# Selected attention on VectorE: the removal of finished dense units moved behind a step's copy of the meta keys and its logits

## The chip, the cores and the metric

One core of one Trainium2 chip runs the whole program. The metric is the device time of one execution in microseconds (us); the times given are medians over several runs. Engines are called by their names: TensorE multiplies matrices, VectorE, ScalarE and GpSimd work on vectors, and SyncE issues the loads of weights.

## What is computed

The reference is a network of two blocks of two layers each on 512 tokens of 1024 features, in float32; the first block has 16 meta tokens ahead of them. The change sits in its first layer, whose mixer has two halves. One half is a gated linear attention (GLA). The other is a selected attention (DSA) of 8 heads: an index score picks 128 keys for each query, and the softmax runs over those alone. Cut to what matters:

```python
_, idx = lax.top_k(score, topk)
logits = jnp.einsum('bqhd,bqkhd->bhqk', qb, kg).astype(jnp.float32) * dh ** -0.5
logits = jnp.where(ok[:, None], logits + bias, NEG_INF)
p = jax.nn.softmax(logits, axis=-1)
oa = jnp.einsum('bhqk,bqkhd->bqhd', p, vg) * silu(ag)
return jnp.concatenate([oa, ob], axis=-1) @ w_out     # ob: the GLA half
```

## The kernel before, in words

The kernel works on all keys under a mask rather than on gathered ones: the bias and the mask of a tile are added by GpSimd (line 2700, into a double buffer `bm`), and VectorE adds them to the scores.

**The steps of the selected attention.** The stage runs 40 steps i, over 5 tiles of queries (the 16 meta tokens, then four tiles of 128) and 8 heads. A step is spread over four engines, each with its own order written out by hand:

- TensorE (`soft_pe`, line 1037): `turn(i)` transposes the exponentials of step i (lines 1072 for the meta keys, 1075 for the others); in every second step `scores` computes the scores of the steps i+2 and i+3 (line 1054) and `values` multiplies by the values for the steps i-2 and i-1 (line 1093); one step after a tile ends, `spread` transposes the tile's factors (line 1108); last comes `fill(i)`, some k-steps of dense matrix products that have nothing to do with the softmax (line 686).
- VectorE (`soft_dve`, line 1127): `between(i)`, then `meta_out(i)`, which copies the transposed meta keys out of PSUM (line 1159), then `logits(i+2)`, which turns scores and bias into logits and their maximum (line 1142). At steps with i % 8 == 1 (from 9 on) `weigh` and `gated` finish the tile before (lines 1178 and 1190).
- ScalarE (`soft_act`, line 1214): the exponentials of step i (line 1228), the copy of the turned probabilities of step i-1 (line 1237), and the upper halves of coming weights (`split_high`, line 639).
- GpSimd: the masked bias `bm` of a step (line 2700), and after the steps 9, 13, 17 and 23 the lower halves of coming weights (`split_low`, line 667).

**The dense units.** The fills compute twelve units: four of the gate `ag` and then the eight of the output projection of the GLA half (`out_gla`, 128 features times 528 tokens each). How many k-steps each step takes is a list, `DSA_KSTEPS` (line 1794). A finished unit is removed from PSUM on VectorE by `dsa_evict_dve` (line 1807): for `out_gla` one addition into the residual H (line 1815). All eight `out_gla` units use the same two PSUM banks, 5 and 6 (line 165), and `unit_steps` (line 720) lets the first k-step of a unit wait until the unit before it has been removed from them (`wait_slot`, line 669). By the list, the eight units end in the fills of the steps 7, 9, 11, 13, 16, 20, 24 and 28, and `dsa_between` (line 1829) removes each one step later, in the steps 8, 10, 12, 14, 17, 21, 25 and 29. The next unit begins in the fill of that same step, except after the last one.

```python
DSA_KSTEPS = [8, 8, 4, 4, 4, 4, 2, 2] + [2] * 7 + [1] * 14 + [0] * 11
add("out_gla", "w_out_ab", 0, D // 2, D // 2, 0, D, "D", "W", [5] * 8)

def dsa_between(eng, i):          # VectorE's part
    for n, end in enumerate(DSA_ENDS):
        if end == i - 1:
            dsa_evict_dve(eng, n)
```

In a `Soft` object, `meta` says whether there are meta keys, and `skip` is 8 times that: 8 here. The second block's attention uses the same `soft_dve` with `meta` False.

Of the kernel before, what the change touches and what calls it, by code (L numbers as in the profile page):

```python
# [47 lines left out]
def token_tile(t):  # L48

    return (0, META) if t == 0 else (META + P * (t - 1), P)  # L50
# [211 lines left out]
def program(nc, inp, const_in, buckets_in, out, bias_line):  # L262
# [3 lines left out]
    def S(name):  # L266

        if name not in sems:
            sems[name] = ctx.enter_context(nc.semaphore(name))
        return sems[name]  # L270
# [190 lines left out]
    def halves(ap, width):  # L461
        return ap.rearrange("p (a b) -> p a b", a=2) if len(ap.shape) == 2 else ap
# [479 lines left out]
    def step(eng, ins):  # L942

        key = "dve_step" if eng is dve_e[0] else "act_step" if eng is act_e[0] else "pool_step"
        chain[key] = chain.get(key, 0) + 1
        ins.then_inc(S(key), 1)
        eng.wait_ge(S(key), chain[key])
# [26 lines left out]
    def gate_low(dve, tag, i, tile0, tile, off=0):  # L974
        c0, n = token_tile(tile)
        c0 -= off
        t4 = tmp[:, i % 2, 0:4 * n].rearrange("p (q c) -> p q c", q=4)
        hi, lo = mixparts[tag](tile0)
        dve.wait_ge(S(tag + "_mix_high"), i + 1)
        nc.vector.tensor_tensor(lo[:, :, c0:c0 + n], t4, hi[:, :, c0:c0 + n].bitcast(F32), ALU.subtract).then_inc(S(tag + "_mix_low"), 1)  # L980
# [146 lines left out]
    def soft_dve(dve, A, ready):  # L1127
        tg = A.tag
        ready(dve)
        N = len(A.steps)  # L1130

        def logits(i):
            t, h = A.steps[i]
            c0, n = token_tile(t)
            w = A.width(t)
            dve.wait_ge(S(tg + "_scores"), i + 1)
            if i >= 2:
                dve.wait_ge(S(tg + "_probs_turned"), i - 1)
            b = A.bias(dve, i, t, h, n, w)
            s0 = A.score_bank(i)  # L1140
            if A.negated:
                nc.vector.tensor_tensor_reduce(out=A.lg[0:n, i % 2, 0:w], in0=A.flat(i)[0:n, 0:w], in1=b, scale=A.scale(t, n, h), scalar=BIG,
                                               op0=ALU.add, op1=ALU.min, accum_out=A.mx[0:n, i % 2, :]).then_inc(S(tg + "_logits"), 1)
                return
            if A.parts(i) == 1:
                o, z = A.lg[0:n, i % 2, 0:w], ps[0:n, s0, 0:w]
            else:
                o, z, b = halves(A.lg[0:n, i % 2, 0:w], w), ps[0:n, s0:s0 + 2, 0:w // 2], halves(b, w)
            nc.vector.scalar_tensor_tensor(out=o, in0=z, scalar=A.scale(t, n, h), in1=b, op0=ALU.mult, op1=ALU.add).then_inc(S(tg + "_logits"), 1)
            dve.wait_ge(S(tg + "_logits"), i + 1)  # L1150
            nc.vector.tensor_reduce(A.mx[0:n, i % 2, :], A.lg[0:n, i % 2, 0:w], AX.X, ALU.max, negate=True).then_inc(S(tg + "_max"), 1)

        def meta_out(i):
            t, h = A.steps[i]
            c0, n = token_tile(t)
            dve.wait_ge(S(tg + "_probs_turned"), i + 1)
            if A.probs_free(i) > 0:
                dve.wait_ge(S(tg + "_values"), A.probs_free(i))
            nc.vector.tensor_copy(A.probs(i)[0:META, 4 * P:4 * P + n], ps[0:META, A.meta_at, 0:n]).then_inc(S(tg + "_meta_out"), 1)

        def invert(ti):
            c0, n = A.tail_slots(ti)
            dve.wait_ge(S(tg + "_exp"), HEADS * ti + HEADS)
            r = A.mx[0:n, A.sums(ti):A.sums(ti) + HEADS, :]
            step(dve, nc.vector.reciprocal(r, r))
            nc.vector.tensor_copy(A.factors[0:n, :].rearrange("p (h e) -> p h e", h=HEADS), r.broadcast_to([n, HEADS, HD])).then_inc(S(tg + "_recip"), 1)

        def weigh(ti):

            c0, n = A.tail_slots(ti)  # L1170
            dve.wait_ge(S(tg + "_spread"), ti + 1)
            w4 = A.weighed[:, 0:4 * n].rearrange("p (q c) -> p q c", q=4)
            s4 = ps[:, A.spread_at, :].rearrange("p (q c) -> p q c", q=4)[:, :, 0:n]
            if A.gate is None:
                ins = nc.vector.tensor_copy(w4, s4)
            else:
                A.gate_ready(dve)
                ins = nc.vector.tensor_tensor(w4, s4, A.gate[:, :, c0:c0 + n], ALU.mult)
            ins.then_inc(S(tg + "_weighed"), 1)

        def gated(ti):
            c0, n = A.tail_slots(ti)
            dve.wait_ge(S(tg + "_weighed"), ti + 1)
            dve.wait_ge(S(tg + "_values"), HEADS * ti + HEADS)
            if ti >= 2:
                dve.wait_ge(S(tg + "_mix_low"), ti - 1)
            w4 = A.weighed[:, 0:4 * n].rearrange("p (q c) -> p q c", q=4)
            s4 = ps[:, A.out_at[ti % 2], :].rearrange("p (q c) -> p q c", q=4)[:, :, 0:n]
            t4 = tmp[:, ti % 2, 0:4 * n].rearrange("p (q c) -> p q c", q=4)
            nc.vector.tensor_tensor(t4, s4, w4, ALU.mult).then_inc(S(tg + "_gated"), 1)  # L1190
        logits(0)
        logits(1)
        for i in range(N):
            ti = i // HEADS - 1
            if ti >= 0 and i % HEADS == 0:
                invert(ti)
            if A.between:
                A.between(dve, i)
            if A.meta:
                meta_out(i)  # L1200
            if i + 2 < N:
                logits(i + 2)
            if ti >= 0 and i % HEADS == 1:
                weigh(ti)
                gated(ti)
            if ti >= 0 and i % HEADS == 3:
                gate_low(dve, tg, ti, A.tile0, A.tiles[ti], A.off)
        ti = len(A.tiles) - 1
        invert(ti)
        weigh(ti)  # L1210
        gated(ti)
        gate_low(dve, tg, ti, A.tile0, A.tiles[ti], A.off)
# [410 lines left out]
    def second_dve(dve):  # L1623
# [35 lines left out]
        step(dve, nc.vector.tensor_scalar(qroot[:, :, :], qroot[:, :, :], -1.0, None, ALU.mult))  # L1659
        out_pool_dve(dve, 3)  # L1660
        soft_dve(dve, mla, lambda e: None)
        out_tail_dve(dve, M_OUT, False, "ffn1")
        ffn_dve(dve, 1)
# [1107 lines left out]
    def _(dve):  # L2771
# [45 lines left out]
        dsa.rounds = rounds  # L2817
        step(dve, nc.vector.memset(pt_first[:, :, 4 * P:5 * P], 0.0))
        soft_dve(dve, dsa, lambda e: e.wait_ge(S("side_in"), 32))
        out_tail_dve(dve, OG + 4, True, "cd")  # L2820
        late_scale_dve(dve, "cd")
# [151 lines left out]
```

## Time and profile before

| what | us |
|---|---|
| median of 3 runs | 2463.92 |
| lowest, highest of them | 2463.84, 2463.97 |
| the profiled execution | 2464.6 |
| its span, first to last instruction | 2462.7 |
| TensorE busy in it | 2426.4 |

The profiled execution is 0.7 us above the median, and its span leaves out 1.9 us around the instructions. The mean granted clock of TensorE was 0.999 of its full speed. Timelines give the start of an instruction in us from the start of the span, its duration, engine, line, operation and tiles; in square brackets stands how long the engine had been idle before it and who released it. Instructions of one kind that follow each other are merged (x4). Ends of TensorE's matmuls are modelled.

### The profile page before, as it was taken

The numbers are of one execution on the slowest core, as the hardware profiler recorded it, in microseconds if no ns is written. First come the engines' busy times: TensorE is split into PE (matmuls) and PEld (weight loads), VectorE is DVE, ScalarE is ACT, GpSimd is POOL, SyncE is SP. The second block draws the span as 40 slices with busy tenths as digits, with TensorE's granted clock in tenths as the row PEclk, the third lists the DMA queues.
The fourth block names the chain that finished last, engine by engine and source line by source line (L and its number), as shares of the span: only waits on it lengthen the run. The fifth ranks groups of instructions, "written<-read, shape, count | busy, mean of one in ns | idle before, by whom it ended". The sixth has DMA issues, their size and how long they took to land.

```text
span 2462.7 us, 33271 instructions
## 1 busy us (share of the span) xinstructions
PE 2426.4 (99%) x13275; PEld 2021.9 (82%) x13275; DVE 1261.1 (51%) x2234; ACT 1028.9 (42%) x1661; POOL 1325.0 (54%) x1010
## 2 busy tenths in 40 slices
PE   8999989999999999999999999999999999999999
PEld 7899878876688888887788888888888888888887
DVE  5676455155575544556563535563525543644443
ACT  4433453256663333436652434442424322533332
POOL 4233444412266767533276767576766544667673
PEclk9999999999999999999999999999999999999999
DMA  4223113210133232322133332333332333232322
GB/s 139 69 70 96 44 36 121 76 45 27 52 102 119 86 120 86 102 64 67 48 99 103 103 103 87 104 104 100 99 107 86 103 103 100 73 118 86 120 86 86
DMA packets 216451, 217.79 MB, mean 88 GB/s; under 512 B 10679, under 2 KB 213170, under 8 KB 216298
## 3 DMA queue, kind: packets, MB, share of 16 engines
q1 hardware_dynamic: 216096, 215.61, 27.6%
q8 instruction: 106, 1.74, 0.3%
q14 instruction: 47, 0.39, 0.0%
q10 hardware_dynamic: 202, 0.06, 0.0%
HBM read 213.53 MB, written 2.12 MB: 88 GB/s over the span
## 4 chain that ended last, share of the span: by engine, by line
PE 94%; DVE 2%; ACT 2%; issue 1%; POOL 0%; DMA 0%; SPq 0%; DVEq 0%; ACTq 0%; POOLq 0%
PE ps L693 58%; PE ps L556 10%; PE ps L686 6%; PE ps L560 5%; PE ps L696 5%; PE ps L690 2%; PE ps L1054 1%; PE ps L1093 1%; PE ps L1075 1%; PE ps L2403 1%; PE ps L2464 1%; PE ps L1898 1%; PE ps L715 0%; ACT wh L639 0%; PE ps L2269 0%
## 5 line engine op out<-in xcount | busy, mean ns | idle before, releaser
L667 POOL TENSOR_TENSOR wl<-raw,wh 128x512 fp32r<-128x512 f32 (+1 forms) x650 | 861.3, 1356 | 1048.6 <-ACT wh L639 1017.3
L693 PE MATMUL ps<-N,wh 128*128 128x512 f32 x2208 | 683.8, 391 | 0.0
L693 PEld LDWEIGHTS ps<-N,wh 128*128 128x128 f32 x2208 | 410.5, 187 | 87.5 <-issue 2.9
L639 ACT ACTIVATE wh<-raw 128x2048 fp32r<-128x2048 f32 (+4 forms) x181 | 309.3, 1709 | 413.0 <-PE ps L693 324.1
L693 PE MATMUL ps<-N,wl 128*128 128x512 f32 (+1 forms) x1104 | 429.6, 389 | 0.0
L693 PE MATMUL ps<-GH,wh 128*128 128x512 f32 x824 | 323.1, 392 | 0.0
L693 PE MATMUL ps<-GH,wl 128*128 128x512 f32 x824 | 320.7, 389 | 0.0
L693 PE MATMUL ps<-GL,wh 128*128 128x512 f32 x824 | 320.7, 389 | 0.0
L693 PEld LDWEIGHTS ps<-N,wl 128*128 128x128 f32 (+1 forms) x1104 | 206.6, 187 | 44.2
L1352 DVE SCALAR_TENSOR_TENSOR H<-ps,H 128x512 f32<-128x512 f32 x96 | 66.4, 691 | 298.0 <-PE ps L693 297.9
L693 PEld LDWEIGHTS ps<-GH,wh 128*128 128x128 f32 x824 | 154.7, 188 | 32.9 <-issue 1.0
L693 PEld LDWEIGHTS ps<-GH,wl 128*128 128x128 f32 x824 | 154.7, 188 | 32.1
L693 PEld LDWEIGHTS ps<-GL,wh 128*128 128x128 f32 x824 | 154.7, 188 | 31.5
L538 POOL TENSOR_TENSOR wl<-raw,wh 128x512 fp32r<-128x512 f32 x108 | 148.9, 1395 | 36.5 <-ACT wh L533 36.5
L538 POOL TENSOR_TENSOR swl<-ssum,swh 128x512 fp32r<-128x512 f32 x108 | 137.8, 1307 | 10.3 <-ACT swh L533 10.3
L577 DVE TENSOR_TENSOR ps<-ps,xs 128x256 f32<-128x256 f32 x252 | 101.2, 428 | 59.7 <-PE ps L560 57.2
L1339 DVE TENSOR_TENSOR GL<-ps,GH 128x512 fp32r<-128x512 f32 x88 | 60.9, 692 | 136.7 <-ACT GH L1280 136.7
L533 ACT ACTIVATE wh<-raw 128x512 fp32r<-128x512 f32 x108 | 63.6, 621 | 157.6 <-PE ps L560 76.8
L1280 ACT ACTIVATE GH<-ps 128x512 fp32r<-128x512 f32 x88 | 52.5, 596 | 141.2 <-DVE ps L1337 141.2
L571 ACT ACTIVATE xs<-ps 128x512 f32<-128x512 f32 x108 | 64.4, 597 | 106.1 <-PE ps L560 106.1
L696 PE MATMUL ps<-wh,NH 128*128 128x256 f32 (+1 forms) x320 | 91.0, 284 | 0.2 <-ACT dv L2076 0.2
L696 PE MATMUL ps<-wl,NH 128*128 128x256 f32 (+1 forms) x320 | 89.7, 280 | 0.0
(472 smaller groups left out, 4529.9 us busy)
## 6 DMA issues: line engine op xcount, KB each, us to landing
raw<-in_ffn_w_gate SPq DMA_DIRECT2D x44, 1024.0 KB, 5.3
raw<-in_ffn_w_up SPq DMA_DIRECT2D x44, 1024.0 KB, 5.3
raw<-in_ffn_w_down SPq DMA_DIRECT2D x32, 1024.0 KB, 5.1
raw<-in_w_in_ab SPq DMA_DIRECT2D x15, 1024.0 KB, 5.5
raw<-in_w_in_cd SPq DMA_DIRECT2D x14, 1024.0 KB, 5.0
raw<-in_ffn_w_down SPq DMA_DIRECT2D x16, 768.0 KB, 4.9
raw<-in_c_w_in SPq DMA_DIRECT2D x12, 1024.0 KB, 5.0
raw<-in_w_out_ab SPq DMA_DIRECT2D x8, 512.0 KB, 3.4
```

What stands on the lines that cost most here:

```text
L533: nc.scalar.activation(seven_left(b, name, wh, swh), seven_full(b, name), ACT.Copy).then_inc(S("weights_high"), 1)
L538: nc.gpsimd.tensor_tensor(seven_left(b, name, wl, swl), seven_full(b, name), seven_left(b, name, wh, swh).bitcast(F32), ALU.subtract).then ...
L556: nc.tensor.matmul(o.rearrange("p (a b) -> p a b", a=2) if right[0] == "B" else o, seven_left(b, left, wh, swh)[:, k, :], seven_both(right ...
L560: last = nc.tensor.matmul(o[:, 0:QN], seven_left(b, left, wl, swl)[:, k, :], seven_high_part(right, k), start=False, stop=k == QT - 1, ski ...
L571: nc.scalar.activation(xs[x][:, :], ps[:, bank, :], ACT.Copy).then_inc(S("gate_copy"), 1)
L577: add = lambda o, x, y: nc.vector.tensor_tensor(o, x, y, ALU.add)
L639: nc.scalar.activation(wh[:, b % 2, 0:k, 0:w], raw[:, b % 2, 0:k, 0:w], ACT.Copy).then_inc(S("weights_high"), 1)
L667: nc.gpsimd.tensor_tensor(wl[:, b % 2, ks, 0:w], raw[:, b % 2, ks, 0:w], wh[:, b % 2, ks, 0:w].bitcast(F32), ALU.subtract).then_inc(S("wei ...
L686: last = nc.tensor.matmul(ps[0:m1 - m0, bank + h, 0:T // 2], w[:, s, k, m0:m1], x(k)[:, h * (T // 2):(h + 1) * (T // 2)], start=start, sto ...
L693: last = nc.tensor.matmul(ps[0:m1 - m0, bank, 0:SEQ], w[:, s, k, m0:m1], x(k), start=start, stop=stop)
L696: last = nc.tensor.matmul(ps[0:n_tok, bank, 0:total], x(k)[:, c0:c0 + n_tok], w[:, s, k, 0:total], start=start, stop=stop)
L1352: nc.vector.scalar_tensor_tensor(out=H[:, m, META:T], in0=ps[:, bank_of(u), :], scalar=0.5, in1=H[:, m, META:T], op0=ALU.mult, op1=ALU.add ...
```

## The change

In `soft_dve`, the call of `between` goes behind `meta_out(i)` and `logits(i + 2)` for every step from `skip` on, where there are meta keys. For the steps 0 to 7, and for an attention without meta keys, the order stays.

```diff
             if ti >= 0 and i % HEADS == 0:
                 invert(ti)
-            if A.between:
+            first = not A.meta or i < A.skip
+            if A.between and first:
                 A.between(dve, i)
             if A.meta:
                 meta_out(i)
             if i + 2 < N:
                 logits(i + 2)
+            if A.between and not first:
+                A.between(dve, i)
             if ti >= 0 and i % HEADS == 1:
                 weigh(ti)
                 gated(ti)
```

## Rows read from the trace of the kernel before

**Rows 1.** The chain of waits of the whole program: shares by engine.

```profile
PE 94%; DVE 2%; ACT 2%; issue 1%; POOL 0%; DMA 0%; SPq 0%; DVEq 0%; ACTq 0%; POOLq 0%
```

**Rows 2.** Busy time in one stretch, steps 8 to 30 (A:B, length, engines, clock, DMA).

```profile
278.00:331.00 53.00, 48.36 (x411) 38.37 (x410) 25.50 (x87) 24.59 (x74) 29.97 (x32) 1.00 0.13 41
```

**Rows 3.** Timeline of TensorE and VectorE, step 21 and the turn of step 24.

```profile
308.56 0.27 PE L1072 MATMUL ps<-K,lg 128*16 128x128 f32 x1
308.76 0.71 DVE L1815 TENSOR_TENSOR H<-ps,H 128x528 f32<-128x528 f32 x1 [1.28 <-PE ps L686]
309.38 0.27 DVE L1159 COPY pt<-ps 16x128 f32<-16x128 f32 x1
309.52 0.51 PE L686 MATMUL ps<-MH,wh 128*128 128x264 f32 x2 [0.47 <-DVE H L1815]
309.58 0.42 DVE L1142 CUSTOM_DVE_ANT_0 lg<-ps,bm_first 128x272 f32<-128x272 f32 x1
...
315.02 0.28 PE L1072 MATMUL ps<-K,lg 128*16 128x128 f32 x1 [0.43 <-ACT lg L1228]
```

**Rows 4.** Timeline of VectorE, the removal and the logits of step 8.

```profile
278.38 0.71 DVE L1815 TENSOR_TENSOR H<-ps,H 128x528 f32<-128x528 f32 x1 [0.55 <-PE ps L686]
...
280.83 0.31 DVE L1142 CUSTOM_DVE_ANT_0 lg<-ps,bm_first 128x144 f32<-128x144 f32 x1 [1.56 <-POOL bm_first L2700]
```

**Rows 5.** Timeline of TensorE: the fill of step 8 and the spread of step 9.

```profile
279.16 0.51 PE L686 MATMUL ps<-MH,wh 128*128 128x264 f32 x2
...
281.57 0.39 PE L1108 MATMUL ps<-K,factors 16*128 16x16 f32 x4 [0.46 <-DVE pt L1159]
```

**Rows 6.** Timeline of GpSimd ahead of the bias of step 10.

```profile
277.48 2.73 POOL L667 TENSOR_TENSOR wl<-raw,wh 128x512 fp32r<-128x512 f32 x2 [12.57 <-ACT wh L639]
```

**Rows 7.** Timeline of TensorE and VectorE: scores and fill of step 10; logits and fill of step 14.

```profile
283.77 0.52 PE L1054 MATMUL ps<-akT,aqT 64*128 64x144 f32 x4
...
284.80 0.51 PE L686 MATMUL ps<-MH,wh 128*128 128x264 f32 x2
...
293.72 0.44 DVE L1142 CUSTOM_DVE_ANT_0 lg<-ps,bm_first 128x272 f32<-128x272 f32 x1
...
294.20 0.51 PE L686 MATMUL ps<-MH,wh 128*128 128x264 f32 x2
```

**Rows 8.** Timeline of TensorE, ScalarE and VectorE, step 17 and the turn of step 18.

```profile
299.22 0.27 PE L1072 MATMUL ps<-K,lg 128*16 128x128 f32 x1
...
299.75 0.38 ACT L1237 ACTIVATE pt<-ps 128x256 f32<-128x256 f32 x1 [0.75 <-PE ps L1075]
...
300.84 0.50 PE L686 MATMUL ps<-MH,wh 128*128 128x264 f32 x2
...
301.12 0.69 DVE L1178 TENSOR_TENSOR weighed<-ps,agT 128x512 f32<-128x512 f32 x1 [0.45 <-PE ps L1108]
...
302.07 0.27 PE L1072 MATMUL ps<-K,lg 128*16 128x128 f32 x1 [0.24 <-DVE weighed L1178]
```

**Rows 9.** Timeline of ScalarE, VectorE and TensorE, step 25 and the turn of step 26.

```profile
318.71 0.49 ACT L1237 ACTIVATE pt<-ps 128x384 f32<-128x384 f32 x1 [0.84 <-PE ps L1075]
...
319.69 0.49 PE L686 MATMUL ps<-MH,wh 128*128 128x264 f32 x2
319.98 0.69 DVE L1178 TENSOR_TENSOR weighed<-ps,agT 128x512 f32<-128x512 f32 x1 [0.32 <-PE ps L1108]
...
320.93 0.27 PE L1072 MATMUL ps<-K,lg 128*16 128x128 f32 x1 [0.26 <-DVE weighed L1178]
```

**Rows 10.** Timeline of TensorE: the turn of step 30, after the last removal.

```profile
330.59 0.28 PE L1072 MATMUL ps<-K,lg 128*16 128x128 f32 x1 [1.38 <-ACT lg L1228]
```

**Rows 11.** Busy time and granted clock in stretches here and in a later stage.

```profile
329.00:332.40 3.40, 2.02 (x16) 1.15 (x16) 1.47 (x5) 2.90 (x7) 1.31 (x1) 1.00 0.00 0
538.00:541.00 3.00, 1.32 (x7) 0.74 (x6) 2.27 (x3) 1.94 (x5) 3.00 (x3) 1.00 0.00 0
541.00:545.00 4.00, 4.00 (x12) 3.32 (x13) 4.00 (x7) 1.91 (x3) 2.71 (x2) 0.57 0.03 8
```

## The prediction

> **What bounds the kernel now.** I read the chain of waits first. TensorE carries 94% of it [rows 1], so the change counts only where it makes TensorE wait or spares it a wait. The busy times by stretch come next: the eight moved removals lie in the steps 8 to 29, between 278 and 331 us, and there TensorE works 48.36 of 53.00 us [rows 2]. All the idle time that the change could win back is 53.00 - 48.36 = 4.64 us. Last I read the timelines of the four engines step by step. The row to see is the fill of step 21: TensorE has been idle for 0.47 us, and what released it is VectorE's removal (L1815), which ended at 308.76 + 0.71 = 309.47 [rows 3]. TensorE thus needs the two banks back in the very step in which VectorE empties them. In the other steps the removal ends just in time: at step 8 at 278.38 + 0.71 = 279.09, and the fill starts at 279.16 [rows 4, 5].
>
> **The change, part by part.** Nothing is added or taken away; no DMA moves, and no queue of SyncE or GpSimd is passed. In eight steps the removal now stands behind one copy and one logits instruction. In front of it come two waits, for the turn and for the scores with their bias; behind it in TensorE's order stands the fill of the same step, and everything after it. From the removal's start to the start of the fill it takes 309.52 - 308.76 = 0.76 us [rows 3]; its slot on VectorE is 309.38 - 308.76 = 0.62 us, and a copy's is 309.58 - 309.38 = 0.20 us. For logits I take the duration as their slot.
>
> Step 8. The logits of step 10 wait for the masked bias, which GpSimd gives out only after two pieces of coming weights (277.48 + 2.73 us, then the first bias) [rows 6]. They start at 280.83 and take 0.31, so the next instruction can go at 281.14 [rows 4]. That next one is now the removal: the fill starts at 281.14 + 0.76 = 281.90 in place of 279.16 [rows 5], **2.74 us** later. GpSimd's start does not hang on anything that the change moves. TensorE's next wait, 0.46 us for the copy of step 9 [rows 5], does not take this up, since the turn that this copy needs stands behind the fill in TensorE's own order: it comes later by as much.
>
> Steps 10 and 12. At step 10 the scores end at 283.77 + 0.52 = 284.29; logits 0.31, then 0.76: the fill starts at 285.36 in place of 284.80 [rows 4, 7], **0.56 us** later. Step 12 has the same distance from scores to fill and is counted the same: **0.56 us**.
>
> Step 14. The logits, one tile wider, already start at 293.72, as the scores arrive; 0.44 + 0.76 gives 294.92 in place of 294.20 [rows 7]: **0.72 us**.
>
> Step 17. The turn lands 299.75 - 299.22 = 0.53 us after its start, and the copy can then go. With 0.20 + 0.42 for copy and logits the removal starts at 300.37 and the fill at 301.13 in place of 300.84 [rows 3, 8], 0.29 late. Behind it TensorE waits 0.24 us anyway, for the weighing, and that can start at 300.37 + 0.62 = 300.99 in place of 301.12 [rows 8]. So the turn of step 18 moves by something between -0.13 and +0.05 us. I take **0**.
>
> Step 21. The copy could go at 308.56 + 0.53 = 309.09, the removal at 309.09 + 0.20 + 0.42 = 309.71, the fill at 310.47 in place of 309.52 [rows 3]: 0.95 late. The turn of step 24 then waited 0.43 us, for exponentials whose bias hangs on the unit that ended before this stall [rows 3]; this takes up 0.43. **0.52 us** stay.
>
> Step 25. Copy at 318.71; logits 0.55, as they took 0.31 at one tile and 0.42 to 0.44 at two [rows 3, 4, 7]: removal at 319.46, fill at 320.22 in place of 319.69, 0.53 late, of which 0.26 was a wait; the weighing goes from 319.98 to 320.08 [rows 9]. Net between +0.10 and +0.27; I take **0.1**, as the weighing ends that wait last.
>
> Step 29. No unit follows. TensorE is idle 1.38 us there, for ScalarE [rows 10], and the removal is done within it: **0**. Without this cover it would cost up to 0.76.
>
> The earlier logits win nothing beyond that: outside the steps 17, 24 and 25 the exponentials have no wait of TensorE behind them that the fills would not set first.
>
> Sum: 2.74 + 0.56 + 0.56 + 0.72 + 0 + 0.52 + 0.1 = **5.2 us** (4.7 with the logits' slots 0.07 shorter and step 25 at nothing, 5.6 with the upper ends). Later stages hang on TensorE [rows 1] and move along.
>
> **The granted clock.** At step 8 TensorE now does next to nothing for 2.7 us. The trace before has one such lull, in a later stage: between 538 and 541 us TensorE was busy 1.32 of 3.00 us, and from there to 545 the granted clock was 0.57 on average, that is 1.2 GHz for most of it, at a cost of (1 - 0.57) x 4.00 = 1.72 us of dense work [rows 11]. In 329 to 332.4, with 2.02 busy of 3.40, the clock stayed at 1.00, that is 2.4 GHz [rows 11]. The new stall is emptier than either, so it is nearest to the lull that cost. I count **1.4 us**: 0.43 x (4.00 - 0.46), since the wait of step 9 costs nothing at a lower clock, gives 1.5, and a part of the slow stretch may run out within the stall. The ends are 0 and 1.72. The Trainium skill, on the page "TensorE: Matmul & The Clock Gate", section "HAM oscillation — how this bites in real kernels", says that waits between bursts of matmuls send the array back to its half clock, so that each burst starts cold. The case it tells has longer waits than this stall; read so, the clock would hold and the sum stay at 5.2.
>
> Together 5.2 + 1.4 = 6.6 us. The working is on the profiled execution (2464.6 us, span 2462.7), which would come to 2471.2; against the median of the runs, 2463.92, it gives **2470.5 us**.
>
> **The rivals.**
> 1. The clock holds: 2463.92 + 5.2 = 2469.1 us. For it speaks that 1.38 us of idleness at once did not lower it [rows 10, 11]; against it, that the lull before 541 had no idle stretch as long as this stall.
> 2. The bias arrives earlier at step 8 than GpSimd's rows say, or the fill overtakes it: then step 8 costs like step 10, 0.56, and the sum is 5.2 - 2.18 = 3.0: 2466.9 us. Against it speaks that GpSimd's pieces start before step 8 [rows 4, 6].
> 3. Not slower: TensorE does not need the banks so soon, and the earlier copy and logits shorten its waits on the softmax. The point that decides is the fill: if it starts before the removal ends, the eight delays above vanish, and what remains is a gain of at most 0.6 us in each of the steps 9, 17 and 25, bounded in all by the 4.64 us of idle time: 2459.3 to 2463.9 us. The wait on L1815 in rows 3 speaks against it.
> 4. The change does nothing, were all removals in steps below 8. They are not: the rows of L1815 lie in the steps 8 to 29 [rows 3, 4]. This has no chance worth naming.
> 5. The stalls lower the clock more than once, by another 1.7 us: 2472.2 us.
>
> **How the numbers follow.** Forecast 0.50; rival 1 0.33; rival 2 0.07; rival 3 0.04; rival 5 0.06. The range runs from 2467.9 to 2472.0: the forecast with the clock's price between 0.9 and 1.72 and the sum between 4.7 and 5.6, and the whole of rival 1; rivals 2 and 3 and most of 5 lie outside. What a measurement of this kernel can tell from no change is about 0.2%, 4.9 us. The forecast and rival 5 lie above it, and rival 1 lies on it (4.7 to 5.6; about 0.6 of it above): slower 0.50 + 0.06 + 0.20 = 0.76. Same: 0.13 of rival 1, 0.07 and 0.03, rounded 0.22. Faster 0.02, as even the whole idle time of the stretch is less than 4.9 us.
>
> **What the changed profile would show.** The fill of step 8 would be released by VectorE's removal (L1815), after some 2.7 us of idleness, and the removal would follow directly on the logits at 280.8. L1815 would be the releaser of TensorE's fills (L686) in the steps 10, 12, 14, 17, 21 and 25 too, with waits from 0.2 to 1.5 us, where before it was so once. The granted clock around 282 to 286 us would be about 0.6. The idle time of TensorE between the steps 8 and 30 would rise from 4.6 to about 10 us. The prediction is wrong if the fill of step 8 starts before the removal ends, if a later wait takes up the 2.7 us, or if the time falls below 2467.9 us.

## The result, and the profile after

The changed kernel takes **2470.72 us** (median of 10 runs, 2468.54 to 2472.52), the kernel before 2463.97 us in the same session (10 runs, 2463.64 to 2465.69): 6.75 us more, a ratio of 1.0025 with a 95% interval of 1.0017 to 1.0034. The prediction was 2470.5 us.

| what | before | after |
|---|---|---|
| profiled execution, us | 2464.6 | 2471.73 |
| its span, us | 2462.7 | 2469.8 |
| mean granted clock | 0.999 | 0.998 |
| TensorE busy, us | 2426.4 | 2428.7 |

In the changed kernel the removal is line 1818, three lines further down. First the timeline of VectorE at step 8, the copy, the logits of step 10 and the removal, which answers to [rows 4]; then the timeline of TensorE at the same place, which answers to [rows 5]:

```profile
277.98 0.28 DVE L1159 COPY pt<-ps 16x128 f32<-16x128 f32 x1 [0.78 <-PE ps L1075]
280.19 0.31 DVE L1142 CUSTOM_DVE_ANT_0 lg<-ps,bm_first 128x144 f32<-128x144 f32 x1 [1.93 <-POOL bm_first L2703]
...
280.42 0.70 DVE L1818 TENSOR_TENSOR H<-ps,H 128x528 f32<-128x528 f32 x1
```

```profile
278.31 0.29 PE L1093 MATMUL ps<-pt_first,av 128*64 128x16 f32 x4
281.18 0.81 PE L686 MATMUL ps<-MH,wh 128*128 128x264 f32 x2 [2.57 <-DVE H L1818]
281.78 0.64 PE L686 MATMUL ps<-ML,wh 128*128 128x264 f32 x2
...
290.82 0.51 PE L686 MATMUL ps<-MH,wh 128*128 128x264 f32 x2
291.17 0.41 PE L686 MATMUL ps<-ML,wh 128*128 128x264 f32 x2
```

VectorE sits behind the logits, which wait for GpSimd's bias, and the removal goes right after them. TensorE waits 2.57 us for it. And what follows is slow: a pair of matmuls that takes 0.41 us at 291.17 takes 0.64 us at 281.78. The busy times by stretch say why (length, TensorE, its weight loads, VectorE, ScalarE, GpSimd, granted clock, DMA):

```profile
279.00:281.00 2.00, 0.00 (x0) 0.00 (x0) 0.81 (x3) 0.46 (x2) 1.88 (x4) 0.81 0.13 26
281.00:290.00 9.00, 8.36 (x39) 7.19 (x41) 1.52 (x8) 1.64 (x5) 0.74 (x3) 0.50 0.15 53
291.00:292.00 1.00, 1.00 (x9) 1.00 (x10) 0.00 (x0) 0.00 (x0) 1.00 (x2) 1.00 0.00 0
```

TensorE was empty from 279 to 281 us, the granted clock went to 0.50 (1.2 GHz) within the wait (its mean is 0.62 from 280 to 281 us), and it came back (2.4 GHz) only after some 9 us of nearly dense work. The prediction had expected this, but with a slow stretch less than half as long.

The waits of TensorE by releaser in the steps 8 to 30 (us in total, times, longest) show the other change; the first fence is the kernel before, the second the one after:

```profile
PE ps L1108 <- DVE pt L1159: 1.9, 3, 0.7
PE ps L1072 <- ACT lg L1228: 1.8, 2, 1.4
PE ps L1072 <- DVE weighed L1178: 0.5, 2, 0.3
PE ps L686 <- DVE H L1815: 0.5, 1, 0.5
```

```profile
PE ps L686 <- DVE H L1818: 5.6, 6, 2.6
PE ps L1108 <- DVE pt L1159: 1.4, 3, 0.5
PE ps L1072 <- ACT lg L1231: 1.4, 1, 1.4
```

The wait for the removal occurred once before and occurs six times now. The waits for the copy (L1159) and for the weighing (L1178) became 1.0 us shorter. That is all that the earlier copy and logits win, and it stands against 5.1 us more of waiting for the removal. The wait for the exponentials at step 24 (0.43 us, L1228) is gone as well; the turn of that step comes later by more than that.

### The profile page after: what moved, and what is told of

Same layout as the page of the kernel before. It is cut to its first block, busy times and chain, and to the rows that moved or that the text cites. A ratio compares the mean times of both kernels' runs of the same rounds, so it can differ in the third digit from the quotient of the medians.

```text
span 2469.8 us, 33271 instructions
## 1 busy us (share of the span) xinstructions
PE 2428.7 (98%) x13275; PEld 2023.3 (82%) x13275; DVE 1262.5 (51%) x2234; ACT 1028.9 (42%) x1661; POOL 1324.6 (54%) x1010
## 3 DMA queue, kind: packets, MB, share of 16 engines
q8 instruction: 106, 1.74, 0.3%
## 4 chain that ended last, share of the span: by engine, by line
PE 94%; DVE 2%; ACT 2%; issue 1%; DMA 0%; SPq 0%; POOL 0%; DVEq 0%; ACTq 0%
PE ps L693 58%; PE ps L556 9%; PE ps L686 7%; PE ps L560 5%; PE ps L696 5%; PE ps L690 2%; PE ps L1054 1%; PE ps L1093 1%; PE ps L1075 1%; PE ps L2406 1%; PE ps L2467 1%; PE ps L1901 1%; PE ps L715 0%; ACT wh L639 0%; DMA raw<-in_w_in_ab 0%
```

## The experiments

All medians are of 10 or 11 runs, beside the kernel before on the same chip, whose median there was 2464.57, 2464.40 or 2464.62 us in the three sessions (26 to 33 runs each): the first for the first four rows, the second for the next four, the third for the last three. The edits are against the changed kernel unless it is said otherwise.

| kernel | us | above the kernel before | ratio, 95% interval |
|---|---|---|---|
| only step 8 | 2468.21 | +3.64 | 1.0014 (1.0005 to 1.0024) |
| all but step 8 | 2466.48 | +1.91 | 1.0007 (0.9997 to 1.0016) |
| changed, TensorE kept busy | 2469.34 | +4.77 | 1.0019 (1.0009 to 1.0028) |
| changed, bias before weights | 2467.28 | +2.71 | 1.0011 (1.0001 to 1.0020) |
| copy first, at 17 and 25 | 2463.95 | -0.45 | 0.9999 (0.9990 to 1.0007) |
| copy first, from step 8 on | 2465.10 | +0.70 | 1.0003 (0.9994 to 1.0012) |
| before, bias before weights | 2464.52 | +0.12 | 0.9998 (0.9989 to 1.0008) |
| only step 8, kept busy | 2467.51 | +3.11 | 1.0013 (1.0004 to 1.0022) |
| changed, once more | 2471.34 | +6.72 | 1.0025 (1.0016 to 1.0034) |
| changed, kept busy, beside it | 2469.26 | +4.64 | 1.0018 (1.0009 to 1.0028) |
| weights later | 2462.88 | -1.74 | 0.9991 (0.9982 to 1.0000) |

### Step 8 alone, and all steps but it

```diff
-            first = not A.meta or i < A.skip
+            first = not A.meta or i != A.skip
```

> Only step 8's removal stands behind the copy and the logits; the other seven stand ahead, as before. Theory (step 8 costs 2.64 us of waiting for GpSimd's bias, and the emptiness there lowers the granted clock by an amount that differs from run to run): 2463.97 + 2.6 = 2466.6 us with the clock held, up to 2470 with it lowered; the runs spread over more than 1 us, and the profile shows the wait on L1818 at step 8 and a granted clock of 0.5 behind it. Rival (the eight moved removals cost about alike, 7 us by 8): 2464.9 us, the runs within 0.5 us.

The median is 3.64 us above the kernel before, and the runs lie from 2466.54 to 2471.39, a spread of 4.9 us. In the profiled run (2467.16 us, 2.6 above) TensorE waits for the same removal, and the clock holds. The timeline of TensorE, then the stretch with the wait and the one after it:

```profile
281.98 0.51 PE L686 MATMUL ps<-MH,wh 128*128 128x264 f32 x2 [2.56 <-DVE H L1818]
```

```profile
276.00:282.00 6.00, 2.74 (x24) 2.28 (x24) 2.21 (x9) 3.17 (x11) 4.08 (x5) 1.00 0.07 14
282.00:292.00 10.00, 9.54 (x83) 8.42 (x84) 3.69 (x16) 3.51 (x12) 3.93 (x5) 1.00 0.19 64
```

The expected granted clock of 0.5 is not there, while the changed kernel's profile showed it behind the same wait: one and the same wait of 2.6 us lowers the clock in some runs and not in others. The bare wait is the 2.6; the rest of the 3.64 varies from run to run, up to 6.8 us above the kernel before, where 6 had been expected at most.

The runs without a profile bear this out, since each lists the mean granted clock of the whole run. Here it is 0.997 or 0.998 in three runs (2470.98 to 2471.39 us) and 0.999 or 1.0 in the seven others (up to 2468.97). Of the 20 runs of the changed kernel in two sessions, 12 have 0.998, and all of these lie between 2470.49 and 2472.73 us; the four lowest (2468.54 to 2470.18) have 0.999 or 1.0. The lowered clock is thus commoner with all eight removals moved than with the one, which would explain why the medians of this kernel and the next (3.64 and 1.91) add up to less than 6.7. Why it is commoner was not tested.

```diff
-            first = not A.meta or i < A.skip
+            first = not A.meta or i <= A.skip
```

> The removals of steps 10 to 29 stand behind copy and logits, that of step 8 ahead. Theory: 0.56 + 0.53 + 0.62 for the steps 10, 12 and 14 and 0.1 for the rest, no lowered clock: 2463.97 + 1.8 = 2465.8 us, runs within 0.5 us of each other. Rival (the prediction's own terms for these steps, 0.56 + 0.56 + 0.72 + 0.52 + 0.1): 2466.4 us. Rival (these smaller stalls lower the clock as well): over 2467 us with a spread of over 1 us.

1.91 us above the kernel before, with runs from 2465.85 to 2467.11, close to the theory of 1.8 us; the interval holds the rival's sum of 2.5 us too, and no change at all. It is the trace that speaks against the rival: from the turn of step 8 to that of step 30 it takes 54.11 us in place of 52.41, 1.7 more. Seven moved removals cost half of what the one at step 8 costs in the median, and they leave the clock alone: the granted clock is 1.00 over these steps, and the spread is 1.3 us (more than the 0.5 expected). That speaks against the idea that each removal costs about alike.

### What the emptiness costs: TensorE kept busy during the wait

```diff
+            if A.meta and i == A.skip:
+                for _ in range(20):
+                    nc.tensor.matmul(ps[:, 3, 0:T // 2], wh[:, OG % 2, 0, 0:P], MH[:, 4, 0:T // 2], start=True, stop=True)
             if i:
                 A.fill(i)
```

> The changed kernel, and while TensorE waits at step 8 it runs 20 more matrix products (some 2.5 us) into a bank that is free there; their result is read by nobody. Theory (the clock is lowered because TensorE is empty during the wait): the wait stays as long, the clock stays at 1.00, and the time is 2463.97 + 2.6 + 0.56 + 0.53 + 0.62 + 0.1 = 2468.4 us with runs within 0.6 us of each other. Rival (the slow stretch has another cause than the emptiness): 2470.7 us as the changed kernel, spread of some 4 us, granted clock of 0.5 after step 8.

The timeline of TensorE: the 20 products fill the wait, and the fill after them starts about as late as without them, but at full speed.

```profile
279.33 2.69 PE L1124 MATMUL ps<-MH,wh 128*128 128x264 f32 x20
282.01 0.51 PE L686 MATMUL ps<-MH,wh 128*128 128x264 f32 x2
282.35 0.41 PE L686 MATMUL ps<-ML,wh 128*128 128x264 f32 x2
```

The median is 4.77 us above the kernel before, 0.4 more than the theory's 4.4. The spread falls to 2.1 us, which is more than the 0.6 expected. The granted clock is 1.00 from 276 to 336 us, here and in the two other profiled runs with these products. The same edit with only step 8 moved:

> Only step 8's removal behind copy and logits, and 20 matrix products that nobody reads run on TensorE during that wait. Theory (the wait costs 2.65 us, all beyond it in the kernel with only step 8 is the clock): 2.5 to 3.0 us above the kernel before in the median, runs within 1.5 us of each other, where the same kernel without the products lay 2.0 to 6.8 us above it. Rival (the spread has another cause): median 3.6 us above, spread of some 5 us.

3.11 us above, from 2.1 to 5.0: the median is 0.1 over the band, and the spread of 2.9 us is larger than the 1.5 expected. The long tail of the kernel with only step 8 (6.8 us above) is gone. With only step 8 the two medians lie just 0.5 us apart and their intervals overlap, so that the products are judged better by the pair below. A part of the spread that is left belongs to the kernel before, which shows it too (the last section): in the profiled run (2468.31 us) the clock fell there, and not behind step 8.

The two kernels that matter were then run side by side on one chip.

> The changed kernel once more, beside the kernel with the 20 products in the same call, so that both stand on one chip. Theory (waits of 4.4 us, and a lowered clock behind step 8 whose price changes from run to run): 2463.97 + 4.4 + a clock price with a median of 1.5 to 2.5 us: 6 to 7 us above the kernel before, runs spread over 3 us or more. Rival (the earlier 6.75 us came from one chip): under 5.5 us above it.

> The changed kernel with 20 products that nobody reads in step 8's wait, beside the changed kernel on the same chip. Theory: 4.2 to 5.0 us above the kernel before and 1.5 to 2.5 us below the changed kernel; the runs spread less than those. Rival (the products change nothing): the median of the changed kernel.

They lie at +6.72 and +4.64 us. The difference, **2.1 us**, is what the emptied TensorE costs in the median; the runs of the changed kernel spread over 3.7 us (2469.00 to 2472.73). The profiled run of the changed kernel fell at the low end (2469.00 us), with the clock at 1.00 in the wait and through all these steps. It gives the bare waits, step by step. Its stretch over the steps 8 to 30, and TensorE's timeline:

```profile
278.20:335.50 57.30, 48.53 (x411) 38.49 (x409) 26.53 (x87) 24.68 (x74) 29.68 (x32) 1.00 0.12 38
```

```profile
278.33 0.27 PE L1072 MATMUL ps<-K,lg 128*16 128x128 f32 x1
...
281.95 0.51 PE L686 MATMUL ps<-MH,wh 128*128 128x264 f32 x2 [2.57 <-DVE H L1818]
...
288.10 0.51 PE L686 MATMUL ps<-MH,wh 128*128 128x264 f32 x2 [0.43 <-DVE H L1818]
...
298.67 0.51 PE L686 MATMUL ps<-MH,wh 128*128 128x264 f32 x2 [0.57 <-DVE H L1818]
...
306.36 0.27 PE L1072 MATMUL ps<-K,lg 128*16 128x128 f32 x1
...
314.68 0.51 PE L686 MATMUL ps<-MH,wh 128*128 128x264 f32 x2 [1.35 <-DVE H L1818]
...
319.53 0.27 PE L1072 MATMUL ps<-K,lg 128*16 128x128 f32 x1
...
335.16 0.28 PE L1072 MATMUL ps<-K,lg 128*16 128x128 f32 x1 [1.38 <-ACT lg L1231]
```

In the kernel before, the turn of step 8 starts 0.98 us ahead of the fill in [rows 5]; its row is this one, of TensorE's timeline before:

```profile
278.18 0.27 PE L1072 MATMUL ps<-K,lg 128*16 128x128 f32 x1
```

The distances between these places, after minus before, are the terms: turn 8 to fill 8, 3.62 - 0.98 = 2.64; fill 8 to fill 10, 6.15 - 5.64 = 0.51; fill 10 to fill 14, 10.57 - 9.40 = 1.17 for two steps; fill 14 to turn 18, 7.69 - 7.87 = -0.18; turn 18 to turn 24, 13.17 - 12.95 = 0.22; turn 24 to turn 30, 15.63 - 15.57 = 0.06 [rows 3, 5, 7, 8, 10]. Together **4.4 us**.

### Why step 8 is the dear one: GpSimd's order

```diff
-            if i in (9, 13, 17, 23):
-                split_low(pool, OG + 1 + (9, 13, 17, 23).index(i))
+            if i in (11, 13, 17, 23):
+                split_low(pool, OG + 1 + (11, 13, 17, 23).index(i))
```

> The changed kernel, with GpSimd's two pieces of weights after the bias of step 11 in place of step 9, so that the bias of step 10 is there early. Theory (GpSimd's order makes the wait of step 8): step 8 costs some 0.5 us like step 10, no lowered clock: 2463.97 + 0.5 + 1.8 = 2466.3 us, runs within 0.5 us. Rival (the wait of step 8 has another cause, the scores or the turn): 2470.7 us with a wait of 2.6 us on L1818 at step 8.

The timeline of VectorE, and of TensorE: the logits now wait 0.16 us, for the scores, and TensorE's wait at step 8 shrinks from 2.57 to 0.80 us.

```profile
278.82 0.31 DVE L1142 CUSTOM_DVE_ANT_0 lg<-ps,bm_first 128x144 f32<-128x144 f32 x1 [0.16 <-PE ps L1054]
...
279.05 0.70 DVE L1818 TENSOR_TENSOR H<-ps,H 128x528 f32<-128x528 f32 x1
```

```profile
279.81 0.51 PE L686 MATMUL ps<-MH,wh 128*128 128x264 f32 x2 [0.80 <-DVE H L1818]
```

The median goes from 6.7 to 2.71 us above the kernel before, and the spread to 1.7 us, where 0.5 had been expected. The expected 2.3 was missed by 0.4. In the trace step 8 costs 0.87 us even so (turn to fill 1.85 us in place of 0.98), and step 10 costs 0.51: between the scores and the fill of step 8 stand the values of the meta tile alone, 0.29 us in the row at 278.31 above, and at step 10 values of 0.66 us, behind which more of the logits and the removal is hidden. The control is the kernel before with the same edit:

> The kernel before, with GpSimd's two pieces of weights after the bias of step 11 in place of step 9: the control for the changed kernel with the same edit. Theory (before the change nobody on TensorE's path waits for that bias): within 0.3 us of the kernel before. Rival (the edit itself wins or costs time, and the changed kernel with it owes its time to that): more than 1 us off.

+0.12 us: the edit alone does nothing that these runs could tell. Before the change, nobody on TensorE's path waited for that bias; the change put somebody there.

### Copy or logits: which of the two holds the removal up

```diff
-            if A.between:
+            late = A.meta and i >= A.skip
+            if A.between and not late:
                 A.between(dve, i)
             if A.meta:
                 meta_out(i)
+            if A.between and late:
+                A.between(dve, i)
             if i + 2 < N:
                 logits(i + 2)
```

(against the kernel before)

> The kernel before, with the removal behind the copy but ahead of the logits in all steps from 8 on. Theory (the logits, with their waits for scores and bias, are what makes the removal late, the copy hardly): +0.4 at step 8, under +0.1 each at the steps 10, 12 and 14, -0.3 at 17, +0.1 at 21, -0.2 at 25: within 0.3 us of the kernel before, and no lowered clock after step 8. Rival (standing behind the copy is what costs): over 2 us above it.

The median is 0.70 us above the kernel before, with an interval that holds no change; the theory's band of 0.3 is missed. The trace of the steps fits the theory all the same: from the turn of step 8 to the spread behind it, it loses 0.4 us against the kernel before, and at the turn of step 30 it is 0.3 us behind. The logits and what they wait for are thus nearly the whole of the 4.4 us of waits, and the copy is not. Where the profiled run (2466.09 us) lost the rest can be read too, and it lies ahead of the edit: from a wait of TensorE at 177 us to the turn of step 8 it falls 1.5 us behind the kernel before, at a granted clock of 0.50 from 178.9 to 182.3 us (the last section). Five of the ten runs lie from 2465.46 us on, and the other five, from 2464.28 to 2464.74, lie where most runs of the kernel before do. That this fall of the clock makes all of the 0.7 in the median is likely, but only the one run has a profile.

The same with `late = A.meta and i > A.skip and i % HEADS == 1`, that is at the steps 17 and 25 alone:

> The kernel before, but in the steps 17 and 25 the removal stands behind the copy and ahead of the logits. Theory (at these two steps the copy releases TensorE's next instruction, the spread, and the removal is needed only behind that; the logits are what made the removal late): 0.3 us less at step 17 and 0.2 to 0.3 less at step 25, so 0.4 to 0.6 us below the kernel before. Rival (a delayed removal always costs, with the copy ahead too): 0.2 to 0.5 us above it.

-0.45 us, which the interval can't tell from nothing. In the profile the spread of step 17 comes 0.29 us earlier, counted from the turn of that step, but the turn of step 18 only 0.21: the weighing now starts right behind VectorE's logits. Step 25 wins nothing that lasts, and at the turn of step 30 the gain is 0.18. The trace thus bears out 0.2 us, less than half of the expectation.

### A version faster than both

The rows of the kernel before show two longer waits near the removals, 0.43 us at step 24 [rows 3] and 1.38 us at step 30 [rows 10]. Both hang on pieces of weights that are not needed until the next stage. This kernel adds to the last one:

```diff
-                if end == i - 1:
+                if end == i - (3 if n == len(DSA_ENDS) - 1 else 1):
                     dsa_evict_act(eng, n)
...
-            if i in (9, 13, 17, 23):
-                split_low(pool, OG + 1 + (9, 13, 17, 23).index(i))
+            if i in (9, 13, 17, 27):
+                split_low(pool, OG + 1 + (9, 13, 17, 27).index(i))
```

> The kernel before with the removal behind the copy and ahead of the logits at the steps 17 and 25, ScalarE's last piece of weights two steps later (step 31 in place of 29) and GpSimd's pieces of step 23 after step 27. Theory (these pieces stand ahead of the exponentials and the bias that TensorE waits for at the steps 30 and 24): 1.0 to 1.4 us less at step 30, 0.2 to 0.4 less at step 24, 0.25 less at 17 and 25: 1.5 to 2.0 us below the kernel before. Rival (the softmax's own chain ends as late without them): within 0.5 us of it.

-1.74 us, within the expectation, with an interval of 0.9982 to 1.0000; all 11 runs (2462.45 to 2463.60) lie below all 26 of the kernel before (from 2464.14). TensorE's timeline at step 30, against [rows 10]:

```profile
328.87 0.27 PE L1072 MATMUL ps<-K,lg 128*16 128x128 f32 x1 [0.64 <-ACT pt L1240]
```

The wait of 1.38 us for the exponentials has become one of 0.64, for the copy of the turned probabilities, and that at step 24 is gone. Counted from turn to turn, the trace wins 0.2 us up to step 18, 0.6 up to step 24 and 0.7 up to step 30, where 0.25, 0.2 to 0.4 and 1.0 to 1.4 had been expected: the total came out, its parts did not. The two new edits were not run apart from each other. It is the fastest of all the kernels here, and of the change it keeps only the copy ahead of the removal, at two steps: the removals stay ahead of the logits.

## Why the prediction was right, point by point

**What bounds the kernel, and the banks.** Right. The paragraph on the changed profile named seven steps in which TensorE would wait for the removal (L1818). With the clock held it does so seven times (6.0 us in all); in the profile with the lowered clock step 10 has no such wait, and six are left. The fill of step 8 is released by the removal, directly behind the logits. TensorE's idle time over these steps rose from 4.6 to 8.8 us (57.30 - 48.53), not to the 10 foretold. That the removal had ended just in time before the change holds for step 8 (279.09 to 279.16), while in the steps 10 to 17 and 25 there lay 0.43 to 0.71 us between its end and the fill; the sum did not go by this. Rival 3 had these fills start before the removal ends; it is out. Rival 2 (step 8 costs like step 10) is out as well: the bias came when GpSimd's rows said.

**The terms of the sum.** Step 8: predicted 2.74, measured 2.64. Steps 10, 12 and 14: predicted 0.56 + 0.56 + 0.72 = 1.84, measured 0.51 + 1.17 = 1.68. Step 17: predicted 0, within -0.13 and +0.05; measured -0.18. Step 21: predicted 0.52, measured 0.22. Step 25: predicted 0.1, measured 0.06. Step 29: predicted 0, and the wait of 1.38 us is there as before. The sum was 5.2, with 4.7 as the lower end; it measures 4.4. The term that was mis-sized is step 21's. Its fill was late by 0.9 us as foreseen, but the stretch up to the turn of step 24 took up 0.65 us (4.85 in place of 5.50), more than the 0.43 that the row prints as idle. The prediction also charged the logits with their whole duration, where the removal follows after 0.35 of 0.42 us; it had named that error as its lower end. Two ends don't come out of their own terms: the upper ends given for the steps 17 and 25 make 5.5 and not 5.6, and the range from 2467.9 to 2472.0 is some 0.7 us wider on either side than the sums that it is said to hold (2468.6 to 2471.2).

**The granted clock.** The mechanism was right: the run of this kernel with the clock held takes 2469.0 us, the runs with it lowered take up to 2472.7, and products that keep TensorE busy take the difference away. That rival 1 had said 2469.1 us for a held clock is chance: its sum is 0.8 us too large, and the kernel before ran 0.7 us slower in that session. The size was not right: counted at 1.4 us, 2.1 in the median, and in the profiled run the fill of step 10 came 9.64 us after that of step 8 in place of 6.15, that is 3.5 us. The ends of 0 and 1.72 were too narrow. Rival 5 (several lowerings, 2472.2) described the upper runs in size, though in the one of them that has a profile (2471.73) it is one long stretch.

The two errors have opposite signs, -0.8 and +0.7, and the total came out within 0.3 us of the measurement. So the 2470.5 is partly luck; the bounds of the two terms were not held.

**The rule of the clock.** The Trainium skill, on "TensorE: Matmul & The Clock Gate", section "HAM oscillation — how this bites in real kernels", describes waits between bursts that send the array to its half clock. This case agrees, with a wait of 2.6 us: it did so in the profiled run after the change. The prediction read the longer waits of the page's case as a limit, under which the clock would hold. The fall behind this shorter wait speaks against that reading, though in other runs the clock did hold.

**What the 0.57 of [rows 11] cost.** The prediction took 1.72 us of dense work as a price. For TensorE it was one, for the kernel not. In the profiled run after the change the clock holds at that later place, and TensorE then waits for VectorE instead:

```profile
550.55 0.39 PE L693 MATMUL ps<-NH,wl 128*128 128x512 f32 x1
552.21 0.44 PE L2429 MATMUL ps<-soft_hi,suffix_r 128*128 128x384 f32 x1 [1.27 <-DVE soft_lo L2529]
```

The same pair of matmuls follows within 0.23 us in the kernel before, where the slow ones run up to 545 us. The shift between the two traces falls by 1.5 us over the slow stretch and is back right behind it; six further profiles in which the clock held there show the same against this trace. The slow stretch lay beside a wait; the row was the wrong yardstick, and it gave a usable number by chance.

## What to carry to other kernels

Before an instruction that gives a buffer back is moved behind another, look up who needs the buffer next, and add up what the new predecessors wait for on other engines: here 0.3 us of logits brought a wait of 2 us on a third engine with them. Where the stall lands on TensorE, count it twice: once as the wait, and once as the clock, whose price differs from run to run, so that a mean over profiles or the spread of the runs shows it and one profile doesn't. Not every stall has this second price: the waits of 0.26 to 1.35 us for the later removals left the clock at 1.00 in every profile, the one of 2.6 us did not in one of three, and one of 1.16 us in another stage did not in three of thirteen (the next section). A slow stretch is worth what it moves at the next wait, and not its length times the clock.

## What the runs showed of the hardware that had not been expected

The same wait of 2.6 us on TensorE left the clock at 2.4 GHz in some executions and lowered it in others, in the profile that shows it for about 10 us, through TensorE's own dense work. Of three profiled executions with this empty wait (the changed kernel twice, and the one with only step 8), one shows it.

The kernel before has such a place too. It lies at 179 to 182 us, behind a wait of 1.16 us, and in the profiled run of the kernel before with GpSimd's order changed the clock fell there, well ahead of any edit. In [rows 11]'s run the same wait took 1.18 us and the clock held. The stretches of the kernel with GpSimd's order changed:

```profile
175.00:178.90 3.90, 2.74 (x31) 2.15 (x29) 2.63 (x7) 0.45 (x4) 0.00 (x0) 1.00 0.71 244
178.90:182.30 3.40, 3.40 (x17) 2.99 (x14) 2.91 (x8) 1.69 (x12) 0.00 (x0) 0.51 0.00 0
```

and of the kernel before:

```profile
178.90:182.30 3.40, 3.40 (x30) 3.07 (x27) 2.75 (x8) 1.86 (x13) 0.00 (x0) 1.00 0.00 0
```

TensorE starts 17 matmuls there at the lower clock and 30 at the higher one. From the end of that wait to the turn of step 8 the first trace loses 1.5 us against the other, and no later wait gives them back. That run took 2465.91 us, 1.4 above its kernel's median. Of the 13 profiled executions on record, three show the fall at this place; the two others are those of the copy-first kernel (from step 8 on) and of the one with only step 8, kept busy. It would account for the second group of times that the kernel before shows (7 of 31 runs in one session lie from 2465.62 to 2466.37, the others from 2463.98 to 2465.00). That these runs all have this cause was not shown.
